# Reordering weight loads, splits and the function-table load around a Strassen-like down projection

## The diff under test

The same operations run, in another order on four engines. SyncE: within a down projection the raw units 2 and 3 of a round are issued behind the blocks (and in round 0 behind the first half of x), and the first two units of the mixer behind the second half of x. ScalarE: the function table for logarithm and exponential is loaded ahead of the late splits of h, three of these splits stand ahead of the split of unit 1, and in round 0 the forms of h stand further ahead of the weight units and blocks. VectorE: the same three low parts ahead of unit 1, unit 3 behind the forms, and in round 0 the split of unit 4 ahead of the takes and that of unit 5 between the takes y11 and y12. TensorE: the first half's sum of squares stands behind four tiles of the last direct unit's work and not behind one.

```diff
--- before.py
+++ after.py
@@ -532,7 +532,7 @@
         NORMAL, LAST = [A11, S1, S2, A12, S4, S3, A22], [A11, S1, S2, S4, S3, A22, A12]
         HI_FIRST = [A11, A12, A22, S1, S2, S4, S3]
         TAKE_NORMAL = ["part", "y11", "y12", "pg", "tq", "y22", "y21"]
-        TAKE_LAST = ["part", "y12", "pg", "tq", "y22", "y21", "y11"]
+        TAKE_LAST = ["part", "y12", "pg", "y22", "tq", "y21", "y11"]
 
         def h_form(n):
 
@@ -600,21 +600,15 @@
                 for p in range(4):
                     weight_units(name, 4 * p, 2)
                     if p:
-                        weight_units(name, 4 * p + 2, 2)
-                    if p:
                         sp.wait_ge(dn_used, 7 * (4 * q + p))
                     else:
                         sp.wait_ge(pair_split, 7 * (NP * (q + 1) - 1))
                     for i, n in enumerate((A11, A12, S4, A22)):
                         sp.dma_start(block_raw[n][:], weights[name][4 * p + i][:, HALF_C * P:]).then_inc(dn_raw, 16)
                     if p == 0:
-                        weight_units(name, 2, 2)
                         sp.wait_ge(pair_used, 7 * NP * (q + 1))
                         sp.dma_start(x[:, 0:KD // 2, :], (x_mid if q else xT)[:, 0:KD // 2, :]).then_inc(x_again, 16)
-                if name == "dn1":
-                    sp.wait_ge(dn_used, used_of(q, 3, A11))
-                    in_unit(0)
-                    in_unit(1)
+                    weight_units(name, 4 * p + 2, 2)
                 sp.wait_ge(dn_used, used_of(q, 3, S2))
                 sp.dma_start(x[:, KD // 2:KD, :], (x_mid if q else xT)[:, KD // 2:KD, :]).then_inc(x_again2, 16)
 
@@ -637,14 +631,13 @@
                 with sp.Fori(lo, n // 4) as i:
                     weight_units(name, 4 * i, 4)
 
+            gate_stage("gu1")
             def in_unit(i):
 
                 U = IN_U + i
                 sp.wait_ge(w_split, U - 1)
                 src = w_in[IN_COLUMNS[i]] if i < IN_N else w_out[i - IN_N]
                 sp.dma_start(raw[:, U % 2, 0:KD * P], src).then_inc(w_landed[U % 2], 16)
-
-            gate_stage("gu1")
 
             def in_feed():
 
@@ -664,7 +657,7 @@
                 for _ in range(n):
                     next(feed, None)
 
-            for i in range(2, 5):
+            for i in range(5):
                 in_unit(i)
             sp.wait_ge(w_used, IN_U)
             sp.dma_start(consts[:], consts_d).then_inc(c_landed, 16)
@@ -957,7 +950,7 @@
                                                        v[:, k, HALF[a]], start=start and n == 0 and term == 0,
                                                        stop=u % 2 == 1 and n == KC // 2 - 1 and term == 2,
                                                        skip_group_check=True)
-                        if sides == (1,) and u % 2 == 0 and n == 0:
+                        if sides == (1,) and u % 2 == 0 and n == 3:
                             sum_half(norm, 0)
                     return ins
 
@@ -1741,8 +1734,11 @@
                     silu(s, 1)
                     if not last:
                         pair_hi_part(name, s + 1, A22)
+                nc.scalar.preload_act_table_set(LOG_EXP)
+                for k in range(8, 11):
+                    split_h_hi(q, k)
                 hi_part(u0 + NC + 1, 1, KC // 2)
-                for k in range(8, KC):
+                for k in range(11, KC):
                     split_h_hi(q, k)
                 act.wait_ge(pair_split, 7 * NP * (q + 1))
 
@@ -1806,22 +1802,21 @@
 
                 act.wait_ge(pair_used, 7 * NP * (q + 1))
                 form_hi(A11)
+                form_hi(S1)
                 unit_hi(2)
-                form_hi(S1)
+                form_hi(S2)
+                form_hi(A12)
                 block_hi_part(0, A11)
                 unit_hi(3)
-                form_hi(S2)
                 block_hi_part(0, A12)
                 block_hi_part(0, A22)
+                form_hi(S4)
                 block_hi_part(0, S1)
-                form_hi(A12)
                 block_hi_part(0, S2)
-                form_hi(S4)
+                form_hi(S3)
+                form_hi(A22)
                 block_hi_part(0, S4)
-                form_hi(S3)
                 block_hi_part(0, S3)
-                form_hi(A22)
-                nc.scalar.preload_act_table_set(LOG_EXP)
                 for p in range(4):
                     if p < 3:
                         unit_hi(4 * p + 4)
@@ -1839,10 +1834,10 @@
                         act.wait_ge(dn_taken, taken_of(q, p, "y21"))
                         square(norm, 2 * p + 1)
                         unit_hi(4 * p + 6)
-                        for n in HI_FIRST[:3]:
+                        for n in HI_FIRST[:5]:
                             block_hi_part(p + 1, n)
                         unit_hi(4 * p + 7)
-                        for n in HI_FIRST[3:]:
+                        for n in HI_FIRST[5:]:
                             block_hi_part(p + 1, n)
                 act.wait_ge(dn_taken, taken_of(q, 3, "y12"))
                 square_half(norm, KD - 2, 0)
@@ -2495,8 +2490,10 @@
                 take(s, 3)
                 take(s, 4)
                 product(KF - 1, NP * (q + 1))
+                for k in range(8, 11):
+                    split_h_lo(q, k)
                 lo_part(u0 + NC + 1, 1, KC // 2)
-                for k in range(8, KC):
+                for k in range(11, KC):
                     split_h_lo(q, k)
 
             def sum_square(y, n, slot, first):
@@ -2580,22 +2577,20 @@
                 unit_lo(2)
                 form(1)
                 form(2)
-                unit_lo(3)
                 form(3)
                 form_lo(A11)
+                unit_lo(3)
                 block_sums(0)
                 for n in NORMAL:
                     if n != A11:
                         form_lo(n)
                     block_lo_part(0, n)
-                    if n == S4:
+                    if n == S3:
                         take(0, "part")
-                take(0, "y11")
-                take(0, "y12")
                 unit_lo(4)
-                for what in TAKE_NORMAL[3:]:
+                for what in TAKE_NORMAL[1:]:
                     take(0, what)
-                    if what == "tq":
+                    if what == "y11":
                         unit_lo(5)
                 for p in range(1, 4):
                     sums(2 * p - 2)
@@ -2604,7 +2599,7 @@
                     block_sums(p)
                     for n in NORMAL:
                         block_lo_part(p, n)
-                        if n == A11:
+                        if n == S2:
                             unit_lo(4 * p + 3)
                     if p < 3:
                         unit_lo(4 * p + 4)
@@ -2612,8 +2607,7 @@
                         take(p, what)
                         if what == "y11" and p < 3:
                             unit_lo(4 * p + 5)
-                        elif what == "y12" and p == 3:
-                            add_half(norm, KD - 2, 0)
+                add_half(norm, KD - 2, 0)
                 add_half(norm, KD - 1, 0)
                 take(3, "y11")
                 if name == "dn1":
```

## What the kernel has to compute

```python
def swiglu(x, w_gu, w_down):
    g, u = jnp.split(x @ w_gu, 2, axis=-1)
    return (jax.nn.silu(g) * u) @ w_down

def trunk_layer(x, pos, C0, n0, m0, ckv_past, kr_past, lw):
    f1 = swiglu(rmsnorm(x, lw['norm_ffn1_pre']), lw['w_ffn1_gu'], lw['w_ffn1_down'])
    x = x + 0.5 * rmsnorm(f1, lw['norm_ffn1_post'])
    mix, state = mixer(rmsnorm(x, lw['norm_mix_pre']), pos, C0, n0, m0, ckv_past, kr_past, lw)
    x = x + rmsnorm(mix, lw['norm_mix_post'])
    f2 = swiglu(rmsnorm(x, lw['norm_ffn2_pre']), lw['w_ffn2_gu'], lw['w_ffn2_down'])
    x = x + 0.5 * rmsnorm(f2, lw['norm_ffn2_post'])
    return x, state
```

## The kernel as it stood

| quantity | value |
|---|---|
| median of 3 runs | 1362.49 us (1362.45 to 1363.23) |
| the profiled execution, its time | 1363.23 us |
| its span, first to last instruction | 1361.5 us |
| TensorE (PE) matmul busy | 1317.3 us, 97% |
| VectorE (DVE) busy | 952.1 us, 70% |
| ScalarE (ACT) busy | 587.9 us, 43% |
| mean granted TensorE clock | 0.989 of full speed |
| first down projection, first direct matmul | at 251.6 us |
| first sum of squares of the last norm | at 1338.4 us |

### One profiled run, no edit

One profiled execution on the slowest core, in us unless ns is written; L12 is line 12 of the kernel. 1 busy time (PEld: TensorE's weight loads), 2 busy tenths in 40 slices (PEclk: granted clock), 3 DMA queues, 4 the chain that ended last, 5 costly groups with the idle time before them and its releaser, 6 DMA issues. The chain is left out here.

```text
span 1361.5 us, 30464 instructions
## 1 busy us (share of the span) xinstructions
PE 1317.3 (97%) x11633; PEld 1233.5 (91%) x11633; DVE 952.1 (70%) x1841; ACT 587.9 (43%) x1120; POOL 144.7 (11%) x275
## 2 busy tenths in 40 slices
PE   9999999999989999999999999989899999999995
PEld 9999999999979968787789888869799999999994
DVE  5999999974587544554553565664889999998555
ACT  5455554733254334444352332233554555564321
POOL 0000000000004005555551000000000000000000
PEclk9999999999999999999999999989999999999998
DMA  4232233232346627777776133314152223323222
GB/s 180 74 124 94 96 117 126 88 99 86 109 180 186 209 89 218 233 216 212 206 229 234 48 125 142 127 48 180 65 182 94 94 95 117 119 100 99 86 72 99
DMA packets 85978, 180.30 MB, mean 132 GB/s; under 512 B 12681, under 2 KB 47498, under 8 KB 83786
## 3 DMA queue, kind: packets, MB, share of 16 engines
q1 hardware_dynamic: 77642, 161.56, 35.5%
q0 software_dynamic: 8192, 16.79, 4.3%
HBM read 162.01 MB, written 16.30 MB: 131 GB/s over the span
## 5 line engine op out<-in xcount | busy, mean ns | idle before, releaser
L1034 PE MATMUL acc<-x_forms,pair_w 128*128 128x272 f32 x1728 | 273.1, 288 | 0.0
L1034 PEld LDWEIGHTS acc<-x_forms,pair_w 128*128 128x128 f32 x1728 | 244.3, 188 | 0.0
L1111 PE MATMUL acc<-x_hi,w_hi 128*128 128x272 f32 x656 | 199.5, 304 | 0.0
L1111 PE MATMUL acc<-x_hi,w_lo 128*128 128x272 f32 x656 | 191.8, 292 | 0.0
L1111 PE MATMUL acc<-x_lo,w_hi 128*128 128x272 f32 x656 | 191.6, 292 | 0.0
L456 POOL DMA_DIRECT2D pg<-in_lat x256 | 137.9, 539 | 203.2 <-issue 137.9
L2211 DVE TENSOR_TENSOR w_lo<-w_raw,w_hi 128x1024 fp32r<-128x1024 f32 (+1 forms) x92 | 108.2, 1176 | 71.6 <-ACT w_hi L1548 71.4
L1548 ACT ACTIVATE w_hi<-w_raw 128x1024 fp32r<-128x1024 f32 (+1 forms) x92 | 93.7, 1019 | 115.3 <-PE acc L1111 51.8
L1111 PEld LDWEIGHTS acc<-x_hi,w_hi 128*128 128x128 f32 x656 | 123.6, 188 | 9.5 <-issue 7.9
L1111 PEld LDWEIGHTS acc<-x_lo,w_hi 128*128 128x128 f32 x656 | 123.6, 188 | 5.2 <-issue 4.7
L1111 PEld LDWEIGHTS acc<-x_hi,w_lo 128*128 128x128 f32 x656 | 123.5, 188 | 3.6 <-issue 3.6
(11 more groups left out here) (425 smaller groups left out, 2873.7 us busy)
## 6 DMA issues: line engine op xcount, KB each, us to landing
w_pair<-in_w_gu SPq DMA_DIRECT2D x68, 512.0 KB, 4.3
pg<-in_key_t SPq DMA_DIRECT2D x256, 96.0 KB, 2.5
w_raw<-in_w_in SPq DMA_DIRECT2D x44, 512.0 KB, 4.8
pg<-in_lat POOLq DMA_DIRECT2D x256, 64.0 KB, 2.7
w_raw<-in_w_dn SPq DMA_DIRECT2D x32, 448.0 KB, 3.4
w_raw<-in_w_gu SPq DMA_DIRECT2D x20, 512.0 KB, 3.4
block_raw<-in_w_dn SPq DMA_DIRECT2D x32, 256.0 KB, 3.6
x_mid<-x SPq DMA_DIRECT2D x2, 2176.0 KB, 8.0
```

The source lines that it names most:

```text
L1034: ins = nc.tensor.matmul(bank, w[:, k * P:(k + 1) * P], v[:, k, :], start=start and k == 0 and term == 0, stop=k == KD // 2 - 1 and term == 2,
L1111: ins = nc.tensor.matmul(acc[0][:, a, 0:HT], w[:, i % 2, k * P:(k + 1) * P], v[:, k, a * HT:(a + 1) * HT], start=k == 0 and term == 0, sto ...
```

## A guess before measuring

The prediction took TensorE to bound both down projections; 9.4 us for the two, about 0.6 us at the mixer's hand-over and 1.0 us at the end made 11 us together: 1373.5 us, range 1368 to 1378.

## Timing with the edit

Slower: a run takes 1.2% more time than it did.

| quantity | before | changed |
|---|---|---|
| median | 1363.23 us (1362.45 to 1364.40, 5 runs) | 1380.02 us (1376.65 to 1381.40, 5 runs) |
| ratio | | 1.0119, 95% interval 1.0104 to 1.0135 |
| profiled execution, its time and span | 1363.23 us, 1361.5 us | 1376.49 us, 1374.8 us |
| PE busy | 1317.3 us (97%) | 1320.1 us (96%) |

The changed kernel is slower by 16.8 us, outside the predicted range of 1368 to 1378 us. The profiled execution, at 1376.49 us, was faster than all five timed runs, so the trace can show only 13.3 us of that in its span.

The account below looks back on a forecast made before the run.

Parts of the forecast that it names:

- later rounds have slack enough for the moved loads: Rounds after round 0 of the down projections: moving their loads later was claimed to add no time.
- Round 0: Entry and round 0 of each down projection: TensorE waits for later splits, about 4.7 us per projection, 9.4 for two.
- has no slack in round 0: VectorE in round 0 of a down projection: without slack, it ends its block splits about 3.9 us later.
- too large term: The forecast for round 0 of the down projections: about 4.7 us per projection, 9.4 us for two.
- The table load: ScalarE, down projection entry: 1.28 us now ahead of unit 1; no longer delays the copy that held TensorE 0.78 us.
- Hand-over to the mixer: Start of the mixer: its first units land behind 1.1 MB of x, costing about 0.6 us.
- The end: Kernel's end: nine more matmuls, 1.1 us, before the first sum of squares, which releases the final VectorE chain: 1.0 us.

## Looking back

### Why the prediction missed: the later rounds had no room for late loads

The change was forecast to cost 11 us (1373.5 us), and it cost 16.8 us: 1380.0 against 1363.2 us. The sign was right. The loss has two main causes. The new orders of ScalarE and VectorE around round 0 make TensorE wait for split weights; with them put back the kernel took 1373.7 us. The new order of loads makes raw weights land late in the later rounds and at the mixer; with it put back the kernel took 1370.0 us. The forecast had priced the first and put the second at nothing but 0.6 us. (A weight unit is a group of direct weights that ScalarE copies and VectorE splits before TensorE uses it; a round p has four, 4p to 4p+3, so that units 12 to 15 are those of round 3, and ends in products of weight blocks.)

How much each cost depends on how it is measured:

| part of the change | medians, this part put back | stretches of the traces |
|---|---|---|
| orders of ScalarE and VectorE around round 0 | 6.3 us | 7.0 us |
| order of loads | 10 us | 5.4 us |
| the rest (what is left with both put back) | 2.1 us | 1.8 us |
| all | 16.8 us | 14.3 us |

The medians' parts add up to more than the whole and are uncertain by 2 to 5 us each; the stretches add up, but leave out what only the slower runs had. So which of the first two is the larger is not shown.

- **The step that failed: "later rounds have slack enough for the moved loads."** In the rounds 1 to 3 the third and fourth unit (4p+2, 4p+3) were loaded ahead of the four weight blocks and now come behind them. They thereby also come behind SyncE's wait for TensorE to finish the products of the round before: in round 3 the load of unit 14 was issued 2.0 us behind the round's first matmul, where it had been issued 13.4 us ahead of it. It then took 5.9 us to land, where the median had been 3.4 us. With 3.4 us it would have landed 5.4 us after the round's first matmul, and TensorE's use of the slot held the copy for 5.5 us before: by this estimate the late issue used up the slack, and the slower transfer behind the blocks overran it. ScalarE waited 4.3 to 6.4 us for unit 4p+2 in the first projection, in round 3 it copied unit 14 2.4 us later than before, and TensorE waited 2.49 us (first projection) and 1.61 us (second) before unit 15. With the loads of these rounds alone put back both waits were gone, and the kernel took 1374.7 us, 5.3 us less by the medians and 3.9 us less by the stretches. The forecast gave no row for the slack, and the two engines that run in order behind the load had none: on VectorE unit 14's split held the block sums (2.87 us) and three block splits (1.90 us), and unit 15's split stood behind them. In round 3 units 14 and 15 are contracted for one half of the columns at first, 21 matmuls and not 42, so unit 15 is wanted 2.6 us after unit 14 and not 5.2 us. With the loads on time TensorE already took it 0.23 us late, so the 2.4 us by which unit 14 was split later went on to TensorE nearly whole.
- **Two moves that each cost little there.** With only the loads changed in the kernel before, 1368.2 us, the listed waits before unit 15 were 0 and 0.69 us. With unit 15's split in its later place and the loads on time, 1364.9 us, there was a gap of 0.23 us and no listed wait. With both, and round 0's orders as before, 1373.7 us, they were 2.08 and 2.75 us. A sum of the moves one by one doesn't give these waits.
- **Round 0: mechanism right, size too large.** Forecast were stalls of 0.7, 0.8 and 2.0 us before units 1, 2 and 3 and 1.5 us before round 1, 4.7 us per projection, with the products of round 0 ending 3.4 us later and VectorE's block splits 3.9 us later. Measured were 0.56, 0.72, 1.64 and 0.93 us and 3.5 us per projection. Counted from the first direct matmul, products and last block split both came 2.8 us later: VectorE started the forms 1.2 us later and idled 2.02 and 0.89 us before units 2 and 3, but its waits of 0.32 and 1.10 us in the kernel before went. That it "has no slack in round 0" was not quite so. The stalls come from the order of the engines and not from the late loads: with the old orders and late loads round 0 took 33.2 us as before, and with the new orders and early loads 36.7 us. The too large term hid part of the missing one. The moves within round 0 were only put back together, so which of them makes which stall is read from the trace and not shown by a run.
- **The table load.** It was priced at 1.28 us on ScalarE, and it is: 252.01 to 253.29, with the next copy at 253.31, 0.02 us behind. The Trainium skill, in "ScalarE: Activation LUTs", section "What ACT_TABLE_LOAD costs", states about 2.66 us in all for a switch, 1.28 of it the load and 1.38 a drain. The load agrees with this trace. Of the drain nothing shows here, as the activation ahead ended 0.02 us before the load began, so the measurement decides for 1.28 us.
- **Hand-over to the mixer.** Forecast 0.6 us. The mixer's first two units now follow 1.1 MB of x, ScalarE waited 2.6 us for the first, and TensorE 1.57 us for x. Of two kernels with the loads of rounds 1 to 3 as before, the one with the mixer's units late took 94.57 us from unit 4 to the mixer, the one with them early 93.07 us: 1.5 us. Putting only these two loads back took the 1.57 us wait away, but moved the time by 0.8 us, within the scatter.
- **The end.** Forecast 1.0 us for nine matmuls ahead of the first sum of squares. They are 0.125 us apart, 1.1 us, and VectorE's chain behind the sum was 23.1 us long before and after, so it starts and ends later by that.
- **What stays open.** The profiled execution, 1376.5 us, holds 13.3 us, and the medians differ by 16.8. It lies near the forecast only because the too large term of round 0 and the missing one of the later rounds partly cancel. A likely part of the rest is the granted clock. In two related kernels TensorE slowed down behind the same waits of round 3: with the mixer's units loaded early the waits were 2.74 and 2.61 us and the clock 0.63 and 0.58 over the next 4 us, with round 0's orders put back they were 2.08 and 2.75 us and the clock 0.57 and 0.63. In the profiled execution of the changed kernel it stayed at 1.00. The stretches behind round 0 were 97.65 and 95.42 us in the first of these kernels and 98.69 and 95.23 us in the second, against 96.98 and 92.70 us. That the slower runs of the changed kernel have this too was not shown, as only one of them was profiled. It would also make the loads worth more than the 5.4 us of the stretches.

### What to carry to other kernels

A load has slack only as far as the whole list of the engine that consumes it has: follow the in-order list behind the wait up to the item that the bounding engine takes next, in the tightest round and not in the typical one (here the last, where half-size work halved the time between two units). Look at the issuing list as well: a load that is moved behind a wait is issued no earlier than that wait ends, whatever the transfer takes. Two moves that are each hidden can spend the same slack; add them in one timeline before calling either free. Keep the transfer that is split first at the head of the queue, and put the bulk that is wanted late behind it.

### What the runs showed of the hardware

Runs of one kernel lay up to 7 us apart (kernel before: 1358.43 to 1365.76 us in 21 runs), and much of it followed the granted TensorE clock: the ten runs below 1361.5 us had a mean clock of 0.993 or 0.994 but for one at 0.989, and the eleven above 1362 us had 0.987 to 0.991. In the traces such differences sit in stretches that no version changed. One is the mixer: from 880 to 920 us the granted clock was 0.85 before, 0.83 in the changed kernel, and 1.00 with the loads put back. The kernel before, then the kernel with the loads put back (columns: stretch, its length, then busy time and instructions of PE, PEld, DVE, ACT and POOL, PEclk, DMA share, GB/s):

```profile
880.00:920.00 40.00, 34.78 (x202) 26.05 (x201) 25.08 (x72) 13.50 (x37) 1.36 (x2) 0.85 0.22 77
```
```profile
880.00:920.00 40.00, 32.67 (x223) 24.86 (x222) 26.10 (x79) 13.85 (x37) 1.36 (x2) 1.00 0.28 97
```

The stretch from the mixer's first scaling of x to the second down projection took 834.3 us in the trace with the loads put back and 838.0 in that of the kernel before, about as much as round 0 of one projection lost. The other is the kernel's start: the first direct matmul came at 251.1 to 251.9 us in the four traces with a granted clock of 1.00 in the first 60 us, and at 253.5 to 253.7 us in the four with 0.97. Differences of stretches that a change touches are steadier than the medians: round 0 took 33.20 to 33.22 us in every trace with the old order and 36.71 to 36.73 us in every trace with the new one. The stretches behind round 0 are not as steady where TensorE waits in them. Of the six waits of 1.61 to 2.75 us before unit 15, four were followed by a granted clock of 0.57 to 0.63 over the next 4 us, with 19 to 22 matmuls in them, and two by 1.00, with 31. The length of the wait alone doesn't decide it here: the clock fell behind one of 2.08 us and not behind one of 2.49 us.
